# A decoder layer on eight cores: reordered first loads, smaller constant tables, last down steps in parts

## The chip, the cores and the metric

One Trainium2 chip, one program on its 8 cores, launched once. The metric is the device time in microseconds (us) of the slowest core. The cores do not talk to each other: each computes 64 of the 512 prompt tokens (plus the 30 tokens ahead of them, which the causal convolution needs) and one of the 8 sample sequences of 8 tokens. Each core reads all weights.

## What is computed

One layer, float32, model width 1024, hidden width 2816, in short:

```
mod = silu(c) @ w_ada + b_ada                        # 9 vectors of 1024: shift, scale, gate x 3
x = x + 0.5*gt1*swiglu(rmsnorm(x, g1)*(1+sc1)+sh1)   # w_ffn1_up, w_ffn1_down
proj = (rmsnorm(x, gm)*(1+scm)+shm) @ w_in           # a, g, p of 512 columns
u = a*sigmoid(g);  v = silu(layernorm(causal depthwise conv of u, width 31))
p = per group: (trailing mean over 2/4/8/16 - token) @ w_pool * scale
x = x + gtm*(concat(v, p) @ w_out)
x = x + 0.5*gt2*swiglu(rmsnorm(x, g2)*(1+sc2)+sh2)   # w_ffn2_up, w_ffn2_down
y = rmsnorm(x, g_final)                              # outputs: y and the last conv and pool inputs
```

## The kernel before, in words

**The stream.** All large weights are cut on the host into equal steps of 1 MB (128 partitions x 2048 float32) and laid out in the order in which they are used (`stream_steps`, `STEPS`). A step is one of these: `("ada", s, c, h)`, half h of the input rows of half c of modulation vector s; `("up", f, j, h)`, half of unit j (256 hidden columns, gate and value) of feed-forward f; `("down", f, j)`, the 256 rows of the down projection that unit j feeds; `("in", part, h)` and `("out", q)` of the mixer. There are 112 of them. The SP queue issues every one, in order, into 9 buffers (`w_raw`, L366); from the tenth on it first waits until TensorE has finished the step 9 places back (`step_done`).

**The arithmetic.** Products are made to float32 precision from rounded parts. ScalarE writes a rounded copy of a step (`w_hi`, L607, 6 buffers), VectorE writes what is left (`w_lo`, L813, over the raw buffer), and TensorE makes three products (L386, L389, L394): high by high, low by high, high by low. The activations are split in the same way (`hid_hi`, `hid_lo`, `hm_hi`, `hm_lo`). The ada steps are not split: TensorE multiplies raw weights with `cond` (L426). Their result is then rounded by ScalarE (`cond_hi`, L690), its rest is written by VectorE (`cond_rows`, L830), and TensorE adds the bias row to all tokens (L407) and hands the result out to the tokens (L439, `hand_out_mod`); ScalarE copies it to `mod` (L700).

**The head.** SP issues `vec` (small vectors and the conditioning), `rows_raw` (26 bias and gain rows of 512, twice, in 128 partitions) and `con` (constants, 621 columns), and then the stream, with `x` ahead of step 2. ScalarE makes silu of the conditioning from `vec` (L705), which TensorE needs for the first ada step. VectorE rounds the rows and the constants.

**The mixer.** TensorE turns the gated `u_tok` to channels by a matmul with a permutation matrix in `con` (`turn_in_order`, L532), which puts the 30 tokens ahead in front; ScalarE copies the result to `conv_ext` in two pieces (L751, L752), and VectorE multiplies the windows with the taps.

**The tail.** The stream ends with up(1,10,0), up(1,10,1), down(1,8), ada(8,1,0), ada(8,1,1), down(1,9), down(1,10). down(1,8) is an ordinary split step. The last two, `QUARTERED`, are loaded as four DMAs of 256 KB each (L364) and worked off by quarters (half c of the output columns, half k of the rows): ScalarE rounds (L616), VectorE takes the rest (L886), TensorE multiplies three times (L476, L477, L479). The second half (c = 1) of down(1,10) is not split, but multiplied as float32 (L484, `hid_whole`). The hidden values of unit 10 are turned after down(1,8). The rest of ada(8,1) is worked off in this order: ScalarE rounds (L690) right after ada(8,1,1), then come the quarters of down(1,9); VectorE takes the rest (L830) and then the quarters; TensorE hands out (L407, L439) and then multiplies down(1,9). Last come the gated residual (L905, L908), the final norm and two stores of y.

All waits are written out by hand with semaphores, and each engine works off its program in order.

Of the kernel before, what the change touches and what calls it, by code (L numbers as in the profile page):

```python
# [22 lines left out]
P = 128  # L23
# [45 lines left out]
def stream_steps():  # L69
# [23 lines left out]
QUARTERED = (("down", 1, FF_UNITS - 2), ("down", 1, FF_UNITS - 1))  # L93
# [10 lines left out]
LAST_ADA = AT["ada", N_MOD - 1, COLS - 1, 1]  # L104
LATE_UNITS = ((5, 0), (6, 0), (6, 1), (7, 0), (7, 1), (8, 0))
HANDED_OUT = {i + (2 if step[1:3] in LATE_UNITS else i != LAST_ADA): step[1:3]
# [4 lines left out]
TAKEN_UP = {i + is_split(i): unit for i, unit in HANDED_OUT.items() if i != LAST_ADA}  # L111
# [39 lines left out]
REST_ROW = 64  # L151
# [35 lines left out]
def trunk(nc, x_in, stream, vectors, row_vectors, w_pool, conv_state, pool_state, passed_in, consts, y_out, u_out,  # L187
          pool_out, passed_out):
    ctx = ExitStack()
    with ctx:  # L190
# [104 lines left out]
        def quarter_split(n, c):  # L295

            return n == 0 or c == 0
# [30 lines left out]
        def turn_released(n):  # L328

            special = {T_CONV: (ext_ready, 2), T_POOL: (pooled_ready, 1), T_POOL_MIX: (pool_mix_ready, GROUPS),  # L330
                       T_MEAN: (centred, 1), T_VAR: (ln_std, 1)}
            return special[n] if n in special else (turn_lo, rest_use(n) + 1)
# [13 lines left out]
        def _(sync):  # L346
            sync.dma_start(vec[:], vectors).then_inc(vec_in, 16)
            sync.dma_start(rows_raw[:], row_vectors).then_inc(rows_in, 16)
            sync.dma_start(con[:], consts).then_inc(con_in, 16)
            for i in range(N_STEPS):  # L350
                if i == 2:
# [7 lines left out]
                if STEPS[i] in QUARTERED:  # L359
# [13 lines left out]
        def _(pe):  # L373
# [31 lines left out]
            def row_everywhere(out, row, stop):  # L405

                return nc.tensor.matmul(out[0:TOKENS], onehot[:, row:row + 1].broadcast_to([P, TOKENS]),  # L407
                                        rows_split[:], start=True, stop=stop)
# [21 lines left out]
            def hand_out_mod(s, c):  # L430

                u = COLS * s + c
                if u == 0:
                    pe.wait_ge(rows_ready, 4)
# [29 lines left out]
            def down_in_quarters(n):  # L464
# [3 lines left out]
                for c in range(COLS):  # L468
                    out = acc[0:KEPT, c]
                    for k in range(2):  # L470
# [10 lines left out]
                        else:  # L481
                            pe.wait_ge(quarter_ready[n][2 * c + k], 16)
# [44 lines left out]
            def turn_in_order(use, tokens_in):  # L527
# [26 lines left out]
            for i, step in enumerate(STEPS):  # L554
# [19 lines left out]
                if step in (("ada", 3, 0, 1), ("down", 1, FF_UNITS - 3)):  # L574
                    turn_hidden(0 if kind == "ada" else 1, FF_UNITS - 1)
                if i == CONV_T_AT:
                    pe.wait_ge(u_ready, 1)
                    turn_in_order(T_CONV, u_tok)
# [21 lines left out]
        def _(act):  # L600
# [8 lines left out]
            def hi_quarters(n):  # L609

                act.wait_ge(step_done, SPLIT_STEPS[len(SPLIT_STEPS) + n - HI_SLOTS] + 1)
                for c in range(COLS):
                    for k in range(2):
                        if quarter_split(n, c):
                            act.wait_ge(quarter_ready[n][2 * c + k], 16)
# [70 lines left out]
            def hi_cond_rows(i, s, c):  # L686
                u = COLS * s + c
                act.wait_ge(step_done, i + 1)
                act.wait_ge(*((cond_rows_lo, u) if u else (rows_ready, 4)))
# [12 lines left out]

            act.wait_ge(vec_in, 16)
# [4 lines left out]
            for i, step in enumerate(STEPS):  # L708
# [4 lines left out]
                if kind == "ada":  # L713
# [5 lines left out]
                    if h == 1:  # L719
# [15 lines left out]
                if step in (("ada", 3, 0, 1), ("down", 1, FF_UNITS - 3)):  # L735
                    hi_hidden(0 if kind == "ada" else 1, FF_UNITS - 1)
# [11 lines left out]
                if i == CONV_T_AT:  # L748
                    act.wait_ge(turn_done, T_CONV + 1)
                    t = turned(T_CONV, CHUNKS, TOKENS)  # L750
                    nc.scalar.activation(conv_ext[:, :, 0:CONV_P], t[:, :, 0:CONV_P], ACT.Copy).then_inc(ext_ready, 1)  # L751
# [397 lines left out]
```

## Time and profile before

| | us |
|---|---|
| median of three runs | 376.08 (375.01 to 379.48) |
| the profiled execution | 375.51 |
| span of its slowest core (core 5) | 373.7 |
| spans of the eight cores | 369.1 to 373.7 |
| busy in that span: TensorE, VectorE, ScalarE | 306.9, 248.2, 207.7 |
| moved by DMA | 119.67 MB |

The span reaches from a core's first to its last instruction; the device time of the same execution is 1.8 us longer. The page of the profile is of the slowest core. In rows of the timeline the columns are the start and the duration in us, the engine, the line of the kernel, the operation, and what it writes and reads; "x4" says that four such instructions stand in the row; brackets tell how long the engine was idle before it and what released it. PE is TensorE, PEld its weight load, ACT is ScalarE, DVE is VectorE, SPq and ACTq are the DMA issues of SyncE and ScalarE.

### The profile page before, as it was taken

To read this page: it belongs to the slowest core of one execution; us is meant where nothing else is said; L and a number is where in the kernel's file an instruction comes from. 1 tells how busy PE (TensorE), PEld (TensorE's weight loads), DVE (VectorE), ACT (ScalarE), POOL (GpSimd) and SP (SyncE) were. 2 spreads that over 40 slices of the span, in tenths; PEclk is the share of its full clock that TensorE was granted. 3 is DMA by queue.
4 is the path that set the end of the run, shared out by engine and by line. 5 is a ranking of instruction groups with operands and counts; after the bars stand their busy time and mean duration, and the time that the engine had idled before them with its cause. 6 is when DMAs were issued, how large, how long until landed. Compare 5 with 4: busy or idle time off the path is not lost.

```text
span 373.7 us, 3692 instructions; the slowest of 8 cores (369.1 to 373.7 us)
## 1 busy us (share of the span) xinstructions
PE 306.9 (82%) x1378; PEld 167.2 (45%) x1378; DVE 248.2 (66%) x214; ACT 207.7 (56%) x230; POOL 2.1 (1%) x8
## 2 busy tenths in 40 slices
PE   0466559999999999745989976599999999989983
PEld 0011227665665666211546631354555555555541
DVE  2002527886877787311857898878988787768764
ACT  1063146775666666122477434495867777666653
POOL 0000000000000000000000000000000000000000
PEclk9998869999999999995899998999999999999998
DMA  7999999999999999999999999999999999999921
GB/s 183 332 333 329 338 345 338 353 339 340 345 306 338 347 340 340 344 345 349 340 330 333 349 337 331 331 350 331 348 340 335 345 346 339 326 351 336 292 101 32
DMA packets 18167, 119.67 MB, mean 320 GB/s; under 512 B 2199, under 2 KB 2327, under 8 KB 4070
## 3 DMA queue, kind: packets, MB, share of 16 engines
q1 hardware_dynamic: 17954, 119.07, 94.5%
q8 instruction: 11, 0.18, 0.2%
q0 software_dynamic: 112, 0.22, 0.2%
q10 hardware_dynamic: 84, 0.15, 0.1%
q14 instruction: 6, 0.05, 0.1%
HBM read 118.97 MB, written 0.52 MB: 320 GB/s over the span
## 4 chain that ended last, share of the span: by engine, by line
DMA 62%; PE 21%; DVE 8%; ACT 6%; issue 1%; SPq 1%; ACTq 0%
DMA w_raw<-stream 62%; DVE w_lo L813 6%; PE main L394 5%; ACT w_hi L607 5%; PE main L386 3%; PE main L389 3%; PE acc L394 2%; PE acc L386 2%; PE acc L389 2%; PE main L426 1%; SPq L366 1%; DVE taps L919 1%; DVE scaled L905 1%; PE acc L484 0%; PE acc L479 0%
## 5 line engine op out<-in xcount | busy, mean ns | idle before, releaser
L813 DVE TENSOR_TENSOR w_lo<-w_raw,w_hi 128x2048 fp32r<-128x2048 f32 x74 | 169.2, 2291 | 56.8 <-ACT w_hi L607 56.4
L607 ACT ACTIVATE w_hi<-w_raw 128x2048 fp32r<-128x2048 f32 x74 | 141.3, 1914 | 62.5 <-DMA w_raw<-stream 62.3
L386 PE MATMUL main<-w_hi,hm_hi 128*102 128x512 f32 (+1 forms) x200 | 80.1, 401 | 5.5 <-ACT w_hi L607 5.3
L389 PE MATMUL main<-w_hi,hm_lo 128*102 128x512 f32 (+1 forms) x200 | 79.3, 397 | 0.0
L426 PE MATMUL main<-w_raw,cond 128*32 128x512 f32 x288 | 45.6, 729 | 33.5 <-DMA w_raw<-stream 33.5
L394 PE MATMUL main<-w_lo,hm_hi 128*102 128x512 f32 (+1 forms) x200 | 56.9, 406 | 3.7 <-DVE w_lo L813 3.1
L386 PEld LDWEIGHTS main<-w_hi,hm_hi 128*102 128x102 f32 (+1 forms) x200 | 31.5, 157 | 25.5 <-issue 10.9
L394 PEld LDWEIGHTS main<-w_lo,hm_hi 128*102 128x102 f32 (+1 forms) x200 | 28.1, 155 | 29.8 <-DVE w_lo L813 20.5
L830 DVE SCALAR_TENSOR_TENSOR cond_rows<-main,con,cond_hi 128x512 fp32r<-128x512 f32 x18 | 13.5, 748 | 39.0 <-ACT cond_hi L690 39.0
L389 PEld LDWEIGHTS main<-w_hi,hm_lo 128*102 128x102 f32 (+1 forms) x200 | 31.6, 158 | 13.9
L690 ACT ACTIVATE cond_hi<-main 128x512 fp32r<-128x512 f32 x18 | 10.6, 590 | 37.7 <-PE main L426 37.7
L426 PEld LDWEIGHTS main<-w_raw,cond 128*32 128x32 f32 x288 | 7.0, 116 | 53.1 <-DMA w_raw<-stream 29.1
L386 PE MATMUL acc<-w_hi,hid_hi 128*102 128x512 f32 (+1 forms) x80 | 26.7, 416 | 4.6 <-ACT w_hi L607 4.6
L389 PE MATMUL acc<-w_hi,hid_lo 128*102 128x512 f32 (+1 forms) x80 | 25.5, 400 | 0.0
L394 PE MATMUL acc<-w_lo,hid_hi 128*102 128x512 f32 (+1 forms) x80 | 22.4, 402 | 1.1 <-DVE w_lo L813 0.9
L700 ACT ACTIVATE mod<-main 102x512 f32<-102x512 f32 x12 | 7.1, 590 | 19.9 <-PE main L439 19.9
L677 ACT ACTIVATE sil<-main 102x256 f32<-102x256 f32 (+1 forms) x22 | 8.4, 382 | 15.7 <-PE main L394 15.4
L386 PEld LDWEIGHTS acc<-w_hi,hid_hi 128*102 128x102 f32 (+1 forms) x80 | 11.5, 161 | 10.2 <-issue 6.6
L394 PEld LDWEIGHTS acc<-w_lo,hid_hi 128*102 128x102 f32 (+1 forms) x80 | 11.6, 155 | 9.9 <-DVE w_lo L813 5.5
L389 PEld LDWEIGHTS acc<-w_hi,hid_lo 128*102 128x102 f32 (+1 forms) x80 | 12.9, 161 | 6.4
L407 PE MATMUL main<-rows_split,onehot 128*102 128x512 f32 x18 | 9.1, 506 | 7.0 <-DVE cond_rows L830 7.0
L407 PEld LDWEIGHTS main<-rows_split,onehot 128*102 128x102 f32 x18 | 3.2, 180 | 21.9 <-DVE cond_rows L830 11.4
(97 smaller groups left out, 217.1 us busy)
## 6 DMA issues: line engine op xcount, KB each, us to landing
w_raw<-stream SPq DMA_DIRECT2D x110, 1024.0 KB, 22.9
w_raw<-stream SPq DMA_DIRECT2D x8, 256.0 KB, 18.7
x<-x_in SPq DMA_DIRECT2D x1, 448.0 KB, 13.1
con<-consts SPq DMA_DIRECT2D x1, 310.5 KB, 5.6
rows_raw<-row_vectors SPq DMA_DIRECT2D x1, 256.0 KB, 4.0
wp<-w_pool SPq DMA_DIRECT2D x1, 256.0 KB, 29.1
y_out<-hm SPq DMA_DIRECT2D x1, 144.0 KB
y_out<-hm ACTq DMA_DIRECT2D x1, 144.0 KB
```

What stands on the lines that cost most here:

```text
L366: sync.dma_start(w_raw[:, i % RAW_SLOTS], stream[i]).then_inc(raw_ready[i % RAW_SLOTS], 16)
L386: nc.tensor.matmul(out[c], x_hi[kk], hi[:, kk, cols], start=start and kk == 0, stop=False)
L389: nc.tensor.matmul(out[c], x_lo[kk], hi[:, kk, cols], start=False, stop=False)
L394: ins = nc.tensor.matmul(out[c], x_hi[kk], lo[:, kk, cols], start=False, stop=stop and kk == k - 1)
L407: return nc.tensor.matmul(out[0:TOKENS], onehot[:, row:row + 1].broadcast_to([P, TOKENS]), rows_split[:], start=True, stop=stop)
L426: ins = nc.tensor.matmul(out[STRIP * k:STRIP * (k + 1)], cond[:, KH * h + k], w[:, k], start=h == 0, stop=h == 1)
L607: nc.scalar.activation(w_hi[:, n % HI_SLOTS], w_raw[:, i % RAW_SLOTS], ACT.Copy).then_inc(w_hi_ready, 1)
L677: nc.scalar.activation(sil[0:m, n % 2], tile_of(STEPS[i])[0:m, 0:HID], ACT.Silu).then_inc(sil_ready, 1)
L690: nc.scalar.activation(cond_hi[:], tile_of(STEPS[i]), ACT.Copy).then_inc(cond_rows_hi, 1)
L700: nc.scalar.activation(mod_row(s)[0:TOKENS, c * BANK:(c + 1) * BANK], tile_of(("ada", s, c, 0))[0:TOKENS], ACT.Copy, scale=1.0 if s in SHI ...
L813: nc.vector.tensor_tensor(w_lo[:, i % RAW_SLOTS], w_raw[:, i % RAW_SLOTS], w_hi[:, n % HI_SLOTS].bitcast(F32), ALU.subtract).then_inc(w_lo ...
L830: nc.vector.scalar_tensor_tensor(cond_rows[:, u % 2], tile_of(("ada", s, c, 0)), con[:, C_REST:C_REST + 1], cond_hi[:].bitcast(F32), ALU.mult,
```

## The change

- SP issues step 0 of the stream first; `con` follows ahead of step 1. `vec` and `rows_raw` are issued by ScalarE, ahead of everything else on it.
- `rows_raw` has 64 partitions in place of 128 (rows at 0 and again at 32), and the row matmuls (L407) contract over 64 partitions. `con` shrinks from 621 to 420 columns: the permutation matrix goes, and the hand-out matrix is two columns that VectorE spreads to 102 in three copies in place of one.
- The causal transposition becomes four plain transposes; ScalarE puts the pieces into place with three copies in place of two, the third scaled by a constant that is 0 on core 0 and 1 on the others.
- The tail's order becomes up(1,10,0), up(1,10,1), ada(8,1,0), down(1,8), ada(8,1,1), down(1,9), down(1,10). down(1,8) is still loaded by one DMA, but it is rounded, subtracted and multiplied by quarters. down(1,9) is still split whole, down(1,10) by half.
- The hidden values of unit 10 are turned after ada(8,1,0). The rounding of ada(8,1)'s rows stands between the two halves of down(1,9) on ScalarE and on VectorE, and TensorE hands the result out after down(1,9), ahead of down(1,10).

```diff
@@ stream_steps
             if j >= 2:
+                if f and j == FF_UNITS - 1:
+                    out.append(between[0])
                 out.append(("down", f, j - 2))
-        return out + between + [("down", f, FF_UNITS - 2), ("down", f, FF_UNITS - 1)]
+        return out + between[f:] + [("down", f, FF_UNITS - 2), ("down", f, FF_UNITS - 1)]
...
-QUARTERED = (("down", 1, FF_UNITS - 2), ("down", 1, FF_UNITS - 1))
+QUARTERED = tuple(("down", 1, FF_UNITS - n) for n in (3, 2, 1))
+LOADED_WHOLE = 1
...
-REST_ROW = 64
+REST_ROW = 32
+ROW_PARTS = 2 * REST_ROW
...
-C_PERM = C_WINDOWS + GROUPS * KEPT
-C_IDENT = C_PERM + TOKENS
+C_IDENT = C_WINDOWS + GROUPS * KEPT
 C_HAND_OUT = C_IDENT + TOKENS
-C_REST = C_HAND_OUT + TOKENS
-C_ALL = C_REST + 1
+C_REST = C_HAND_OUT + 2
+C_HALO = C_REST + 1
+C_ALL = C_HALO + 1
@@ sync
-            sync.dma_start(vec[:], vectors).then_inc(vec_in, 16)
-            sync.dma_start(rows_raw[:], row_vectors).then_inc(rows_in, 16)
-            sync.dma_start(con[:], consts).then_inc(con_in, 16)
             for i in range(N_STEPS):
+                if i == 1:
+                    sync.dma_start(con[:], consts).then_inc(con_in, 16)
                 if i == 2:
                     sync.dma_start(x[0:X_ROWS], x_in).then_inc(x_in_sem, 16)
...
-                if STEPS[i] in QUARTERED:
+                if STEPS[i] in QUARTERED[LOADED_WHOLE:]:
@@ tensor
+            def turn_tokens(use, tokens_in):
...
-                    ins = nc.tensor.matmul(out[:, c], tokens_in[0:TOKENS, c * P:(c + 1) * P],
-                                           con[0:TOKENS, C_PERM:C_PERM + TOKENS], start=True, stop=True)
+                    ins = nc.tensor.transpose(out[:, c], tokens_in[0:TOKENS, c * P:(c + 1) * P],
+                                              con[0:TOKENS, C_IDENT:C_IDENT + TOKENS])
...
-                if step in (("ada", 3, 0, 1), ("down", 1, FF_UNITS - 3)):
-                    turn_hidden(0 if kind == "ada" else 1, FF_UNITS - 1)
+                if step in (("ada", 3, 0, 1), ("ada", 8, 1, 0)):
+                    turn_hidden(int(step[1] == 8), FF_UNITS - 1)
@@ scalar
+            act.dma_start(vec[:], vectors).then_inc(vec_in, 16)
+            act.dma_start(rows_raw[0:ROW_PARTS], row_vectors).then_inc(rows_in, 16)
...
-                if step in QUARTERED:
+                if step in (QUARTERED[0], QUARTERED[2]):
                     hi_quarters(QUARTERED.index(step))
-                    if step == QUARTERED[0]:
-                        copy_mod(N_MOD - 1, COLS - 1)
+                if step == QUARTERED[1]:
+                    hi_quarters(1, [0])
+                    hi_cond_rows(i - 1, N_MOD - 1, COLS - 1)
+                    hi_quarters(1, [1])
+                if step == QUARTERED[2]:
+                    copy_mod(N_MOD - 1, COLS - 1)
@@ vector
-            nc.vector.tensor_copy(hand_out[:], con[:, C_HAND_OUT:C_REST]).then_inc(rows_ready, 1)
+            for first, end, r in ((0, OWN, 0), (OWN, KEPT, 1), (KEPT, TOKENS, 0)):
+                nc.vector.tensor_copy(hand_out[:, first:end], con[:, C_HAND_OUT + r:C_HAND_OUT + r + 1].broadcast_to(
+                    [P, end - first])).then_inc(rows_ready, 1)
...
-                if step in QUARTERED:
+                if step in (QUARTERED[0], QUARTERED[2]):
                     lo_quarters(QUARTERED.index(step))
+                if step == QUARTERED[1]:
+                    lo_quarters(1, [0])
+                    lo_cond_rows(N_MOD - 1, COLS - 1)
+                    lo_quarters(1, [1])
```

## Rows read from the trace of the kernel before

**Rows 1.** The page: GB/s in 40 slices; below it the chain's shares by line.

```profile
GB/s 183 332 333 329 338 345 338 353 339 340 345 306 338 347 340 340 344 345 349 340 330 333 349 337 331 331 350 331 348 340 335 345 346 339 326 351 336 292 101 32
...
DMA w_raw<-stream 62%; DVE w_lo L813 6%; PE main L394 5%; ACT w_hi L607 5%; PE main L386 3%; PE main L389 3%; PE acc L394 2%; PE acc L386 2%; PE acc L389 2%; PE main L426 1%; SPq L366 1%; DVE taps L919 1%; DVE scaled L905 1%; PE acc L484 0%; PE acc L479 0%
```

**Rows 2.** Busy time by stretch: us, engines' busy us, PEclk, DMA share, GB/s.

```profile
2.00:5.00 3.00, 0.00 (x0) 0.00 (x0) 0.17 (x1) 0.72 (x2) 0.00 (x0) 1.00 0.88 150
5.00:10.00 5.00, 0.00 (x0) 0.00 (x0) 1.74 (x5) 0.00 (x0) 0.00 (x0) 1.00 0.94 287
320.00:350.00 30.00, 28.29 (x119) 15.31 (x118) 22.86 (x16) 20.00 (x16) 0.00 (x0) 1.00 1.00 332
358.00:362.00 4.00, 2.50 (x18) 1.03 (x11) 2.33 (x5) 2.80 (x6) 0.00 (x0) 1.00 0.12 47
```

**Rows 3.** The DMA view, issues: count, KB each, us to landing.

```profile
con<-consts SPq DMA_DIRECT2D x1, 310.5 KB, 5.6
...
rows_raw<-row_vectors SPq DMA_DIRECT2D x1, 256.0 KB, 4.0
...
vec<-vectors SPq DMA_DIRECT2D x1, 78.0 KB, 1.8
```

**Rows 4.** Timeline of the head: start us, us, engine line op, tiles, count.

```profile
0.75 0.38 SPq L347 DMA_DIRECT2D vec<-vectors  x1
...
2.11 0.90 SPq L366 DMA_DIRECT2D w_raw<-stream  x2
```

**Rows 5.** Waits from 285 to 352 us, the longest group.

```profile
ACT w_hi L607 <- DMA w_raw<-stream: 18.5, 17, 2.6
```

**Rows 6.** Timeline of the tail, slowest core (5).

```profile
351.71 1.92 ACT L607 ACTIVATE w_hi<-w_raw 128x2048 fp32r<-128x2048 f32 x1 [1.54 <-DMA w_raw<-stream]
...
353.74 0.38 ACT L677 ACTIVATE sil<-main 72x256 f32<-72x256 f32 x1
...
355.87 0.41 DVE L894 TENSOR_TENSOR hidden<-main,sil 72x256 f32<-72x256 f32 x1
...
357.21 1.92 PE L426 MATMUL main<-w_raw,cond 128*32 128x512 f32 x16
...
359.20 0.60 ACT L690 ACTIVATE cond_hi<-main 128x512 fp32r<-128x512 f32 x1 [1.59 <-PE main L426]
...
359.70 2.18 ACT L616 ACTIVATE w_hi<-w_raw 128x512 fp32r<-128x512 f32 x4
...
359.83 0.75 DVE L830 SCALAR_TENSOR_TENSOR cond_rows<-main,con,cond_hi 128x512 fp32r<-128x512 f32 x1 [1.67 <-ACT cond_hi L690]
...
360.50 3.71 DVE L886 TENSOR_TENSOR w_lo<-w_raw,w_hi 128x512 fp32r<-128x512 f32 x6
...
360.64 0.50 PE L407 MATMUL main<-rows_split,onehot 128*102 128x512 f32 x1 [1.50 <-DVE cond_rows L830]
...
361.22 0.39 PE L476 MATMUL acc<-w_hi,hid_hi 128*72 128x512 f32 x1
...
365.38 1.88 PE L484 MATMUL acc<-w_raw,hid_whole 128*72 128x512 f32 x4
...
367.30 0.69 DVE L905 TENSOR_TENSOR scaled<-acc,mod 72x512 f32<-72x512 f32 x1 [0.31 <-PE acc L484]
```

**Rows 7.** Timeline of ACT in the tail of core 2.

```profile
347.83 1.92 ACT L607 ACTIVATE w_hi<-w_raw 128x2048 fp32r<-128x2048 f32 x1 [1.12 <-DMA w_raw<-stream]
...
357.10 1.23 ACT L616 ACTIVATE w_hi<-w_raw 128x512 fp32r<-128x512 f32 x2 [0.15 <-DMA w_raw<-stream]
```

**Rows 8.** Timeline of the mixer: the causal transposition and its copy.

```profile
209.28 1.14 PE L532 MATMUL turn<-con,u_tok 102*128 102x102 f32 x8 [0.78 <-DVE u_tok L975]
...
210.46 0.49 ACT L751 ACTIVATE conv_ext<-turn 128x376 f32<-128x376 f32 x1 [1.82 <-PE turn L532]
```

**Rows 9.** Busy time by stretch, early, columns as in rows 2.

```profile
26.00:29.00 3.00, 0.52 (x2) 0.25 (x2) 0.75 (x1) 1.63 (x3) 0.00 (x0) 1.00 0.99 333
30.00:33.00 3.00, 3.00 (x13) 0.45 (x9) 0.75 (x1) 1.53 (x3) 0.00 (x0) 0.50 0.96 330
```

More of the change, by code:

```diff
@@ L101 @@
 LAST_OF_FFN1, LAST_OF_MIXER = AT["down", 0, FF_UNITS - 1], AT["out", len(OUT_PAIRS) - 1]
-LAST_ADA = AT["ada", N_MOD - 1, COLS - 1, 1]
 LATE_UNITS = ((5, 0), (6, 0), (6, 1), (7, 0), (7, 1), (8, 0))
-HANDED_OUT = {i + (2 if step[1:3] in LATE_UNITS else i != LAST_ADA): step[1:3]
+HANDED_OUT = {i + (2 if step[1:3] in LATE_UNITS else 1): step[1:3]
               for i, step in enumerate(STEPS) if step[0] == "ada" and step[3] == 1}
 ROWS_LO_AT = {i + (step[1:3] == (6, 0)): step[1:3] for i, step in enumerate(STEPS) if step[0] == "ada" and step[3] == 1}
-TAKEN_UP = {i + is_split(i): unit for i, unit in HANDED_OUT.items() if i != LAST_ADA}
+TAKEN_UP = {i + is_split(i): unit for i, unit in HANDED_OUT.items() if unit != (N_MOD - 1, COLS - 1)}
 SPLIT_STEPS = [i for i in range(N_STEPS) if is_split(i)]
@@ L405, in row_everywhere @@
             def row_everywhere(out, row, stop):
-                return nc.tensor.matmul(out[0:TOKENS], onehot[:, row:row + 1].broadcast_to([P, TOKENS]),
-                                        rows_split[:], start=True, stop=stop)
+                return nc.tensor.matmul(out[0:TOKENS], onehot[0:ROW_PARTS, row:row + 1].broadcast_to([ROW_PARTS, TOKENS]),
+                                        rows_split[0:ROW_PARTS], start=True, stop=stop)
             def gain_row(n, c):
@@ L718, in _ @@
                         root(0)
-                    if h == 1:
+                    if h == 1 and (s, c) != (N_MOD - 1, COLS - 1):
                         hi_cond_rows(i, s, c)
@@ L734, in _ @@
                         hi_hidden(step[1], step[2] - 1)
-                if step in (("ada", 3, 0, 1), ("down", 1, FF_UNITS - 3)):
-                    hi_hidden(0 if kind == "ada" else 1, FF_UNITS - 1)
-                if step in QUARTERED:
+                if step in (("ada", 3, 0, 1), ("ada", 8, 1, 0)):
+                    hi_hidden(int(step[1] == 8), FF_UNITS - 1)
+                if step in (QUARTERED[0], QUARTERED[2]):
                     hi_quarters(QUARTERED.index(step))
-                    if step == QUARTERED[0]:
-                        copy_mod(N_MOD - 1, COLS - 1)
+                if step == QUARTERED[1]:
[4 more added lines that the diff above has]
+                    copy_mod(N_MOD - 1, COLS - 1)
                 if step == ("down", 0, FF_UNITS - 1):
@@ L875, in lo_hidden, with lo_quarters @@
                                         ALU.subtract).then_inc(turn_lo, 1)
-            def lo_quarters(n):
-                done = 4 * n
-                for c in range(COLS):
+            def lo_quarters(n, halves=range(COLS)):
+                done = 4 * n + 2 * halves[0]
+                for c in halves:
                     for k in range(2):
@@ L952, in _ @@
                     split_to(i + LEAD)
-                if i in ROWS_LO_AT:
+                if i in ROWS_LO_AT and ROWS_LO_AT[i] != (N_MOD - 1, COLS - 1):
                     lo_cond_rows(*ROWS_LO_AT[i])
@@ L1079, in constants @@
             c[t, C_WINDOWS + g * KEPT + t] -= np.float32(1)
-    for t in range(KEPT):
-        c[t, C_PERM + HALO + t] = 1
-    if core:
-        for t in range(HALO):
-            c[KEPT + t, C_PERM + t] = 1
+    c[:, C_HALO] = core > 0
     for t in range(TOKENS):
         c[t, C_IDENT + t] = 1
-        r = 1 if OWN <= t < KEPT else 0
+    for r in range(2):
         for first in range(0, P, STRIP):
-            c[first + r, C_HAND_OUT + t] = -1
-            c[first + 2 + r, C_HAND_OUT + t] = 1
+            c[first + r, C_HAND_OUT + r] = -1
+            c[first + 2 + r, C_HAND_OUT + r] = 1
     c[np.arange(P) % STRIP >= 2, C_REST] = 1
@@ L1103 @@
     rows = np.concatenate([a["b_ada"].reshape(-1, BANK)] + gains)
-    row_vectors = np.zeros((P, BANK), np.float32)
+    row_vectors = np.zeros((ROW_PARTS, BANK), np.float32)
     row_vectors[0:ROWS] = rows
```

45 lines of the change are left out of this document (26 added, 19 removed).

## The prediction

> **What bounds the kernel.** I read the page's slices and chain first, then busy time by stretch, the waits, and last the timelines of head and tail. The slices show that the transfers run at 330 to 350 GB/s from the second slice to about the 36th, and the chain lies for 62% in the landing of stream steps [rows 1]. The stretch from 320 to 350 us gives the steady figures: DMA share 1.00, 332 GB/s [rows 2], so a step of 1.049 MB takes 3.16 us. From 285 us on ScalarE, the first engine to touch a step, waits 17 times for a landing, 18.5 us in all [rows 5]. So compute is ahead of the stream before the tail, and whatever brings the landings forward brings the tail forward by as much. In the tail it is the other way round: down(1,8) is taken up at 351.71, and at 358 to 362 the DMA share is 0.12, while TensorE's last matmuls end at 365.38 + 1.88 = 367.26 and the span at 373.7 [rows 2, 6]. What follows the landing of down(1,8), call it L, is a fixed chain of compute: 15.55 us to the last matmul, 22.0 to the end. So there are two places where time can be won: how early L comes, and how long the chain after it is.
>
> **The head.** Bytes: `con` goes from 621 to 420 columns, 310.5 to 210 KB, and the rows from 256 to 128 KB [rows 3]. That is 228.5 KB, or 234 thousand bytes less per core. At the steady 332 GB/s it is worth 0.7 us. But these transfers are slow where they stand: from 2 to 5 us the DMA share is 0.88 and only 150 GB/s move [rows 2]; at that pace 234 thousand bytes are 1.6 us. Order: SP issues its first DMA at 0.75 and its first stream step at 2.11 [rows 4], so step 0 is issued 1.36 us earlier. These are not won by themselves, as the engines moved the vectors meanwhile, which still must be moved. What the order can give is that large pieces fill the slow first microseconds. The bound above for all of it: from 2 to 10 us 450 + 1435 = 1885 thousand bytes move, where 332 GB/s would give 2656, so 771 thousand are missing, 2.3 us. The bound below is nothing (the start-up loss simply stays, and the few bytes drown in the unevenness of the engines); the bytes alone give 0.7. I take **1.4 us**, a little under the 1.6 at the measured pace, as part of the slowness is a start-up that step 0 will now meet.
>
> The main page of the Trainium skill (Trainium Kernel Development and Optimization, on its rules for DMA) says that DMAs from the SP and ACT queues run on the same 16 engines, and that issuing from several only saves issue time. By that rule the second queue brings no bandwidth, and the head would be worth the 0.7 us of the bytes.
>
> Other edits of the head, each at nothing: ScalarE's two issues (0.4 us each, like SP's) stand ahead of silu, which needs `vec` in any case; its landing took 1.8 us [rows 3] and may take some us more beside step 0, but step 0 itself must land before TensorE can start. If that cover were gone, the first steps would be late by that much, with nine buffers to absorb it. Three short copies for `hand_out` in place of one lie on VectorE, which is busy 1.74 of the 5 us there [rows 2]. On SP, `con` and step 0 change places, nothing waits.
>
> **The mixer.** Eight matmul passes of 1.14 us for the transposition become four transposes, at best a saving of 1.14 and at worst nothing; the third ScalarE copy costs at most the 0.49 of the first [rows 8]. So VectorE's windows start between 0.7 us earlier and 0.5 later. The engines still wait for landings after that [rows 5], so I count nothing.
>
> **The tail, from L = 0.** L is the fifth landing from the end, now of ada(8,1,0); I give all times after it. Known, with 351.71 subtracted [rows 6]: up(1,10,1) ends on TensorE at 2.0; the two ada steps run without a gap at 5.5, so both had landed by about 6; four quarters take ScalarE 2.18 (0.52 apart, 0.62 one), six take VectorE 3.71 (0.61 apart); 18 matmuls of quarters run from 361.22 to 365.38, 0.23 each, 0.69 a quarter; the four float32 ones take 1.88, two ada steps 1.92, the hand-out 361.22 - 360.64 = 0.58.
> - Removed: TensorE's idle time of 1.5 us between the ada steps and the hand-out. Also, VectorE no longer makes the whole rest of down(1,8) ahead of unit 10's hidden values, which came at 4.2; they come at about 2.9.
> - ada(8,1,0) runs from 2.0 to 3.0, the turn of unit 10 to 3.5, its rounded copy to 3.85 on ScalarE, its rest and `hid_whole` on VectorE to 4.5.
> - down(1,8) now lands one step later, at 2.6 to 3.2 (four steps in the 10.3 us that the DMA is busy after L, or the steady 3.16); the bound above is the 5.5 just named. ScalarE's quarters end at 4.5, 5.0, 5.5, 6.0; VectorE's at 5.2, 5.8, 6.4, 7.0; TensorE ends at 7.3.
> - ada(8,1,1) to 8.25. It was done at 7.4 before, so TensorE is 0.85 behind here.
> - down(1,9), first half: rounded by 8.5 on ScalarE even if its quarters land as late as 7.1 and 7.9, VectorE by 9.2, TensorE by 9.5. Then the rows of ada(8,1): ScalarE 8.5 to 9.1, VectorE 9.15 to 9.9. The added order puts them behind two landings, and behind them wait the second half's rounding and rest: VectorE at 10.5 and 11.15. TensorE ends down(1,9) at 11.4.
> - Hand-out to 12.0, first half of down(1,10) to 13.4, the float32 half to 15.2. ScalarE's copy to `mod` lies beside it.
>
> With earlier quarters VectorE sets the pace less and the end is 15.0. Against 15.55 the tail gains 0.3 to 0.6; I take **0.4**. What follows the last matmul (6.4 us) is not changed.
>
> **Sum.** The profiled execution took 375.51, span 373.7. 373.7 - 1.4 - 0.4 = 371.9, and 375.51 - 1.8 = 373.7. The median of the three runs is 0.57 above that execution, so the forecast against 376.08 is **374.3 us**. A measurement of this kernel can tell about 2%, 7.5 us, from no change; all cases below lie within it.
>
> **Rivals.**
> - *The head gives only its bytes* (0.7), the tail 0.4: 376.08 - 1.1 = 375.0. For it: the same engines serve both queues, DMA share was already 0.88 while the small tables moved. Against: they moved at less than half the pace. Chance 0.25.
> - *The head recovers all that is missing* (2.3) and the tail its 0.6: 373.2. For it: step 0's long pieces keep the engines busy from the first moment. Against: start-up is not free. Chance 0.15.
> - *Slower: the rows of ada(8,1) are held up by a landing.* Place: ScalarE's wait for the second quarter of down(1,9), which now stands ahead of L690. In core 2 the third quarter landed at 357.10, L + 9.3 [rows 7]. If the second lands at 9.5, its rounding ends at 10.1, the rows' rest at 11.45, VectorE's second half at 12.7, TensorE has down(1,9) at 13.0 and the end at 16.8: 1.25 longer. With the bytes' 0.7 alone that is 376.6. It costs from a landing at about 8.2 on, and turns the sum against a head of 0.7 from about 8.9. Against it: in core 5 four quarters were rounded from 8.0 on without a wait. Chance 0.12.
> - *The change of order does nothing for the stream* (start-up as long, fewer bytes lost in unevenness), tail 0.4: 375.7. Chance 0.08.
> - *TensorE's clock falls in the tail.* From 26 to 29 us TensorE was busy 0.52 of 3 us, and from 30 to 33 its granted clock was 0.50, 1.2 GHz [rows 9]. At 359.1 to 360.6 it was idle for 1.5 us and did not fall; the new gaps are shorter. One such stretch of 3 us would cost about 1.5 us: 375.8. Chance 0.02.
>
> My own case keeps 0.38. The page TensorE: Matmul & The Clock Gate of the Trainium skill (on the HAM clock gate) says likewise that idleness throttles TensorE to 1.2 GHz; by it the last rival would need longer gaps than I find.
>
> **Range and chances.** From the highest case below (373.2) less the spread of the runs, 372.3, to the slower one, 376.8. Faster by over 2%: 0.02; slower by over 2%: 0.02, for something that no row shows; within: 0.96.
>
> **What would show it.** Head: the rate from 2 to 5 us well above 150 GB/s, TensorE's first matmuls before 8 us, where 5 to 10 us held none [rows 2], and ScalarE's take-up of the last whole split step (up(1,10,1)) some 1.4 us earlier. Tail: from the landing of ada(8,1,0) to the last matmul about 15.1 us, no gap of 1.5 us ahead of the hand-out, VectorE's quarters of down(1,8) ending at L + 7. Wrong: if VectorE or ScalarE is seen waiting for a landing between the halves of down(1,9), or if the rate of the whole stream differs, as a change of 1% there is 3.5 us, more than all terms here.

## The result and the profile after

The changed kernel takes 378.57 us (median of 20 runs, 376.21 to 392.66), the kernel before 377.36 us (median of 20, 375.01 to 386.37). The ratio is **1.0042, with a 95% interval of 1.0022 to 1.0062**: slower by 0.4%, where 0.5% faster was forecast. The measured median lies above the range of 372.3 to 376.8. Medians can include runs in which one die ran slower as a whole; ratios and means below leave these out. For a closer look at small differences I also use the mean of the eight cores' spans, averaged over the runs of a kernel ("mean span"), and the mean granted clock in the same way; the standard error of the mean span is 0.1 to 0.3 us. Chips differ by several us in it, so only kernels of one chip are compared.

The page of the changed kernel (core 7, span 377.0), with TensorE's busy time, the granted clock in 40 slices, the chain by line, and two groups:

```profile
PE 323.4 (86%) x1374; PEld 173.1 (46%) x1374; DVE 247.8 (66%) x219; ACT 206.2 (55%) x234; POOL 2.1 (1%) x8
...
PEclk9999659999999999967899968679899999999999
...
DMA w_raw<-stream 38%; PE main L404 10%; PE main L396 7%; PE main L399 7%; DVE w_lo L831 6%; ACT w_hi L617 5%; PE acc L399 3%; PE acc L396 3%; PE acc L404 3%; PE main L436 3%; DVE v L944 1%; DVE taps L937 1%; PE turn L559 1%; PE acc L489 1%; DVE scaled L923 1%
...
L617 ACT ACTIVATE w_hi<-w_raw 128x2048 fp32r<-128x2048 f32 x73 | 137.4, 1912 | 36.9 <-DMA w_raw<-stream 36.6
...
L436 PE MATMUL main<-w_raw,cond 128*32 128x512 f32 x288 | 51.5, 814 | 25.2 <-DMA w_raw<-stream 16.2
```

TensorE is busy 323.4 us, where it was 306.9, though it has four matmul instructions fewer. The ada matmuls (now L436) take 814 ns each where they took 729. The clock shows more 5s to 8s than the same line of the kernel before did (core 5), whose rows of the same two groups were:

```profile
PEclk9998869999999999995899998999999999999998
...
L607 ACT ACTIVATE w_hi<-w_raw 128x2048 fp32r<-128x2048 f32 x74 | 141.3, 1914 | 62.5 <-DMA w_raw<-stream 62.3
...
L426 PE MATMUL main<-w_raw,cond 128*32 128x512 f32 x288 | 45.6, 729 | 33.5 <-DMA w_raw<-stream 33.5
```

And the chain, which lay for 62% in landings [rows 1], lies there for 38%, with 41% on TensorE, which had 21%: ScalarE's waits for landings fell from 62.3 to 36.6 us in all. TensorE got slower and moved into the bound's place. The mean granted clock is 0.923; the profiled execution of before had 0.927 to 0.957 on its cores.

The head did what it was meant to. By stretch, columns as in rows 2:

```profile
2.00:5.00 3.00, 0.00 (x0) 0.00 (x0) 0.00 (x0) 1.11 (x1) 0.00 (x0) 1.00 0.90 236
5.00:10.00 5.00, 1.04 (x8) 0.20 (x8) 0.90 (x4) 0.22 (x1) 0.00 (x0) 1.00 1.02 265
320.00:350.00 30.00, 29.92 (x134) 17.83 (x133) 25.17 (x19) 19.70 (x18) 0.00 (x0) 1.00 0.99 329
```

From 2 to 5 us 236 GB/s move in place of 150, the steady rate is 329 where it was 332 [rows 2]. The timeline of the head:

```profile
0.75 0.39 SPq L376 DMA_DIRECT2D w_raw<-stream  x1
0.75 0.42 ACTq L713 DMA_DIRECT2D vec<-vectors  x1
...
8.48 0.22 ACT L717 ACTIVATE cond<-vec 128x16 f32<-128x16 f32 x1 [5.37 <-DMA vec<-vectors]
...
8.96 1.93 PE L436 MATMUL main<-w_raw,cond 128*32 128x512 f32 x8 [8.96 <-DVE cond L950]
```

The vectors, which were taken up at 2.58, are taken up at 8.48: on their own queue beside step 0 they come almost 6 us later. TensorE still starts at 8.96, which was 10.50, but it is now the vectors that it waits for last (`cond`).

The tail (core 7):

```profile
356.88 0.38 ACT L687 ACTIVATE sil<-main 72x256 f32<-72x256 f32 x1 [4.50 <-PE main L404]
...
362.33 1.06 PE L436 MATMUL main<-w_raw,cond 128*32 128x512 f32 x8
...
363.47 0.60 ACT L700 ACTIVATE cond_hi<-main 128x512 fp32r<-128x512 f32 x1 [1.78 <-PE main L436]
...
366.26 0.40 PE L489 MATMUL acc<-w_lo,hid_hi 128*72 128x512 f32 x1
...
366.59 0.47 PE L417 MATMUL main<-rows_split,onehot 64*102 64x512 f32 x1
...
366.99 0.47 PE L449 MATMUL main<-cond_rows,hand_out 128*102 128x512 f32 x1
...
367.30 0.39 PE L486 MATMUL acc<-w_hi,hid_hi 128*72 128x512 f32 x1
...
368.69 1.88 PE L494 MATMUL acc<-w_raw,hid_whole 128*72 128x512 f32 x4
```

Ada(8,1,1) is at 362.33, its rows are rounded at 363.47 behind the first half of down(1,9), and no gap of 1.5 us stands ahead of the hand-out (L417). But from the activation at 356.88 (TensorE just done with up(1,10,1)) to the last matmul, 368.69 + 1.88, it is 13.69 us; from 353.74 to 367.26 [rows 6] it was 13.52.

The trace of the clock shows the place best. Around the norm of the second feed-forward TensorE has no work of its own, and `stay_awake` puts filler matmuls there (a row matmul into an unused tile). Of the kernel before:

```profile
256.80 2.10 PE L407 MATMUL g_ps<-rows_split,onehot 128*102 128x512 f32 x8
...
260.44 1.62 PE L407 MATMUL g_ps<-rows_split,onehot 128*102 128x512 f32 x6
...
261.89 0.39 PE L386 MATMUL main<-w_hi,hm_hi 128*72 128x512 f32 x1
...
262.12 0.40 PE L389 MATMUL main<-w_hi,hm_lo 128*72 128x512 f32 x1
```

And the same place in the kernel after:

```profile
261.29 2.09 PE L417 MATMUL g_ps<-rows_split,onehot 64*102 64x512 f32 x8
...
265.05 1.63 PE L417 MATMUL g_ps<-rows_split,onehot 64*102 64x512 f32 x6
...
266.60 0.70 PE L396 MATMUL main<-w_hi,hm_hi 128*72 128x512 f32 x1
...
267.10 0.63 PE L399 MATMUL main<-w_hi,hm_lo 128*72 128x512 f32 x1
```

The fillers are as many (8 and 6), take as long (2.09 and 1.63 us), and follow equally dense work. One thing differs in the rows: 128\*102 became 64\*102, the contraction (the rows that a matmul sums over) runs over 64 partitions. The data are not fewer: in either kernel only 52 partitions hold rows, and the others of the 128 held zeros. In the first kernel the stream's matmuls that follow are 0.23 us apart, at 2.4 GHz; in the second they start 0.43 to 0.50 apart, at 1.2 GHz.

The fillers are not all that changed. The bias rows of the ada results go through the same 64 partitions, and there the rows show a second cost, at full clock. Here is one such matmul (L417) with the hand-out behind it in run 9, which is the changed kernel again (core 0, granted clock 1.00 from 268 to 273 us):

```profile
271.17 0.16 PEld L417 LDWEIGHTS main<-rows_split,onehot 64*102 64x102 f32 x1 [0.41 <-issue]
271.17 0.47 PE L417 MATMUL main<-rows_split,onehot 64*102 64x512 f32 x1
271.57 0.16 PEld L449 LDWEIGHTS main<-cond_rows,hand_out 128*102 128x102 f32 x1 [0.24 <-issue]
271.57 0.48 PE L449 MATMUL main<-cond_rows,hand_out 128*102 128x512 f32 x1
...
271.89 0.40 PE L396 MATMUL main<-w_hi,hm_hi 128*72 128x512 f32 x1
```

And in run 10, the same kernel with these matmuls over 128 partitions (core 0, granted clock 1.00 from 265 to 269 us):

```profile
267.29 0.17 PEld L417 LDWEIGHTS main<-rows_split,onehot 128*102 128x102 f32 x1
267.52 0.39 PE L417 MATMUL main<-rows_split,onehot 128*102 128x512 f32 x1
267.52 0.17 PEld L449 LDWEIGHTS main<-cond_rows,hand_out 128*102 128x102 f32 x1
...
267.75 0.39 PE L449 MATMUL main<-cond_rows,hand_out 128*102 128x512 f32 x1
...
267.97 0.39 PE L396 MATMUL main<-w_hi,hm_hi 128*72 128x512 f32 x1
```

Over 128 partitions the weight load starts 0.23 us ahead of its matmul, beside the matmul before it; over 64 it starts with its matmul. The load of the hand-out behind it starts with the matmul ahead over 128 partitions (267.52), and over 64 only when that one is ending (271.57). From L417 to the stream's next matmul it is 0.72 us in place of 0.45.

### The profile page after: what moved, and what is told of

Read it like the earlier page. It is cut to its first block, busy times and chain, and to the rows that moved or that the text cites. A ratio compares the mean times of both kernels' runs of the same rounds, so it can differ in the third digit from the quotient of the medians.

```text
span 377.0 us, 3694 instructions; the slowest of 8 cores (372.5 to 377.0 us)
## 1 busy us (share of the span) xinstructions
PE 323.4 (86%) x1374; PEld 173.1 (46%) x1374; DVE 247.8 (66%) x219; ACT 206.2 (55%) x234; POOL 2.1 (1%) x8
## 4 chain that ended last, share of the span: by engine, by line
PE 41%; DMA 38%; DVE 11%; ACT 6%; issue 2%; SPq 1%; ACTq 0%; DVEq 0%
DMA w_raw<-stream 38%; PE main L404 10%; PE main L396 7%; PE main L399 7%; DVE w_lo L831 6%; ACT w_hi L617 5%; PE acc L399 3%; PE acc L396 3%; PE acc L404 3%; PE main L436 3%; DVE v L944 1%; DVE taps L937 1%; PE turn L559 1%; PE acc L489 1%; DVE scaled L923 1%
## 5 line engine op out<-in xcount | busy, mean ns | idle before, releaser
L831 DVE TENSOR_TENSOR w_lo<-w_raw,w_hi 128x2048 fp32r<-128x2048 f32 x73 | 165.3, 2289 | 53.3 <-ACT w_hi L617 53.2
L617 ACT ACTIVATE w_hi<-w_raw 128x2048 fp32r<-128x2048 f32 x73 | 137.4, 1912 | 36.9 <-DMA w_raw<-stream 36.6
L396 PE MATMUL main<-w_hi,hm_hi 128*102 128x512 f32 (+1 forms) x200 | 81.4, 407 | 4.2 <-ACT w_hi L617 4.1
L399 PE MATMUL main<-w_hi,hm_lo 128*102 128x512 f32 (+1 forms) x200 | 80.4, 402 | 0.0
L436 PE MATMUL main<-w_raw,cond 128*32 128x512 f32 x288 | 51.5, 814 | 25.2 <-DMA w_raw<-stream 16.2
L404 PEld LDWEIGHTS main<-w_lo,hm_hi 128*102 128x102 f32 (+1 forms) x200 | 29.3, 158 | 27.9 <-DVE w_lo L831 16.7
L396 PE MATMUL acc<-w_hi,hid_hi 128*102 128x512 f32 (+1 forms) x76 | 25.6, 419 | 4.8 <-ACT w_hi L617 4.8
L436 PEld LDWEIGHTS main<-w_raw,cond 128*32 128x32 f32 x288 | 7.4, 126 | 44.8 <-DMA w_raw<-stream 22.0
L404 PE MATMUL acc<-w_lo,hid_hi 128*102 128x512 f32 (+1 forms) x76 | 21.1, 400 | 0.6 <-DVE w_lo L831 0.4
L417 PEld LDWEIGHTS main<-rows_split,onehot 64*102 64x102 f32 x18 | 3.3, 183 | 19.7 <-issue 10.3
L653 ACT ACTIVATE hm<-x 102x512 f32<-102x512 f32 (+1 forms) x8 | 5.0, 627 | 13.2 <-DVE x L926 13.2
```

The costliest lines, as they stand in the source:

```text
L396: nc.tensor.matmul(out[c], x_hi[kk], hi[:, kk, cols], start=start and kk == 0, stop=False)
L399: nc.tensor.matmul(out[c], x_lo[kk], hi[:, kk, cols], start=False, stop=False)
L404: ins = nc.tensor.matmul(out[c], x_hi[kk], lo[:, kk, cols], start=False, stop=stop and kk == k - 1)
L436: ins = nc.tensor.matmul(out[STRIP * k:STRIP * (k + 1)], cond[:, KH * h + k], w[:, k], start=h == 0, stop=h == 1)
L617: nc.scalar.activation(w_hi[:, n % HI_SLOTS], w_raw[:, i % RAW_SLOTS], ACT.Copy).then_inc(w_hi_ready, 1)
L653: nc.scalar.activation(hm[0:m, cols], x[0:m, cols], ACT.Square, accum_out=stats[0:m, b, n:n + 1]).then_inc(sq_done, 1)
```

## The experiments

**Theory A: the row matmuls over 64 partitions let TensorE's clock fall.** It was put to the test first for the fillers alone (A1), later for all row matmuls (A2). Rivals: B, the new tail costs the time; C, the late vectors undo the gain of the head. That the 64 partitions cost time by their weight loads, as shown above, was not tested apart. The first four ran on one chip, where the kernel before had a mean span of 373.32 and a mean clock of 0.941.

**1. Fillers over 128 partitions again.** There are 28 of them, 14 around each of two norms. The 64 added partitions hold zeros, written by VectorE.

```diff
                 for _ in range(n):
-                    row_everywhere(g_ps, 0, True)
+                    nc.tensor.matmul(g_ps[0:TOKENS], onehot[:, 0:1].broadcast_to([P, TOKENS]), rows_split[:],
+                                     start=True, stop=True)
...
+            nc.vector.memset(rows_split[ROW_PARTS:].bitcast(F32), 0.0).then_inc(rows_ready, 1)
```

> The changed kernel, but the 14 and 20-odd filler matmuls that keep TensorE awake around the norms (stay_awake) contract over 128 partitions again (64 of them zero) in place of 64. Theory A (the 64-partition fillers let TensorE's clock fall, TensorE then lags behind the stream into the tail): mean granted clock of the cores back from about 0.923 to about 0.94, the half-clock stretch near 260 us gone on most cores, and 1.5 to 3 us less than the changed kernel, that is a ratio to the kernel before of 0.995 to 1.000. Theory B (the new order of the tail costs the time): clock may move, but the ratio stays at 1.003 to 1.006. Theory C (the vectors on the second queue arrive late and the head gives nothing): ratio stays at 1.003 to 1.006.

Measured: ratio 0.9989 (0.9965 to 1.0014), mean span 372.84, clock 0.927. The stretch near 260 us is whole again. The expected ratio came, but the clock only rose a little, so the fillers are not all of it. (Run 3, on the same chip, has fillers over 64 partitions and the old tail, and a mean span of 373.42.)

**2. The reverse in the kernel before.**

```diff
                 for _ in range(n):
-                    row_everywhere(g_ps, 0, True)
+                    nc.tensor.matmul(g_ps[0:TOKENS], onehot[0:64, 0:1].broadcast_to([64, TOKENS]), rows_split[0:64],
+                                     start=True, stop=True)
```

> The kernel before, with one edit: the filler matmuls contract over 64 partitions in place of 128. Theory A: this edit alone makes the kernel before slower, ratio 1.004 to 1.010, with a mean granted clock near 0.923 and a half-clock stretch after the norm near 260 us. Theories B and C: ratio 1.000 within 0.002.

Measured: ratio 1.0009 (0.9985 to 1.0034), mean span 373.49, clock 0.934. The clock moved the way theory A said, by 0.007. The time did not: the ratio is the one that the rivals expected, and 0.17 us of mean span is within the error. In the kernel before, fillers over 64 partitions alone cost nothing that can be seen. One row of each kernel, the stretch from 254 to 275 us; first the kernel before (core 0), then run 2 (core 0):

```profile
254.00:275.00 21.00, 19.96 (x101) 11.64 (x90) 17.99 (x19) 16.86 (x22) 0.00 (x0) 1.00 1.00 332
```

```profile
254.00:275.00 21.00, 20.14 (x92) 11.38 (x91) 15.92 (x18) 13.71 (x18) 0.00 (x0) 0.92 1.00 343
```

and the kernel after (core 0), then run 1 (core 4):

```profile
254.00:275.00 21.00, 20.15 (x84) 10.97 (x81) 16.23 (x18) 14.48 (x18) 0.00 (x0) 0.84 1.00 337
```

```profile
254.00:275.00 21.00, 19.96 (x98) 11.19 (x91) 18.47 (x20) 16.05 (x21) 0.00 (x0) 1.00 1.00 346
```

The granted clock is 1.00 with fillers over 128 partitions in either kernel; with 64 it is 0.92 in the kernel before and 0.84 in the changed one (0.84 to 1.00 over the cores of both). Over all profiles of this study, 34 of 40 cores had a stretch at half clock there in the five kernels with 64-partition fillers, and none of 72 in the nine kernels with 128.

**3 and 4. The tail.** Run 3 is the changed kernel with the whole tail of before, run 4 the kernel before with the whole new tail. The core of the edit, off in run 3 and on in run 4:

```diff
+                if f and j == FF_UNITS - 1:
+                    out.append(between[0])
...
-QUARTERED = (("down", 1, FF_UNITS - 2), ("down", 1, FF_UNITS - 1))
+QUARTERED = tuple(("down", 1, FF_UNITS - n) for n in (3, 2, 1))
```

> The changed kernel with the tail of the kernel before (order of steps, down(1,8) whole, rows of ada(8,1) ahead of down(1,9)). Theory A: the lag of TensorE stays, ratio 1.003 to 1.007. Theory B: the loss is in the tail, ratio 0.996 (the 1 us that the head brings at 50 to 100 MB). Theory C: ratio 1.003 to 1.006.

> The kernel before with the new tail alone (order, quarters of down(1,8), rows of ada(8,1) between the halves of down(1,9)). Theory A: the tail is 0 to 0.5 us shorter, as TensorE is not behind: ratio 0.998 to 1.001. Theory B: ratio 1.003 to 1.007. Theory C: as theory A.

Measured: run 3 1.0016 (0.999 to 1.0042), mean span 373.42, clock 0.922; run 4 1.0008 (0.9982 to 1.0035), mean span 373.36, clock 0.941. Run 3 is a little under theory A's 1.003 to 1.007, which its interval reaches; B's 0.996 lies outside of it. Run 4 is as A and C expected; B's 1.003 is only just inside its interval. Neither kernel gains by either tail beyond the intervals, so B falls as the cause, and so does the 0.4 us I gave the new one (run 6 says the same). The timeline of run 4 (core 0):

```profile
354.70 0.38 ACT L686 ACTIVATE sil<-main 72x256 f32<-72x256 f32 x1 [3.57 <-PE main L403]
...
364.09 0.39 PE L488 MATMUL acc<-w_lo,hid_hi 128*72 128x512 f32 x1
...
364.77 0.40 PE L485 MATMUL acc<-w_hi,hid_hi 128*72 128x512 f32 x1
...
366.15 1.88 PE L493 MATMUL acc<-w_raw,hid_whole 128*72 128x512 f32 x4
```

From the activation at 354.70 to the last matmul at 368.03 it is 13.33 us, and 13.33 to 13.37 on seven of the eight cores. On the eighth (core 6) it is 14.57: there ScalarE waits 1.59 us for the second quarter of down(1,9), and the rows of ada(8,1) behind it are rounded only at 358.60. In the profiled execution of before it is 12.9 to 13.6, mean 13.20. The new order is no shorter.

**5 and 7. All row matmuls.** Run 5 gives all of them in the changed kernel, bias and gain rows too, 128 partitions; run 7 gives all of them in the kernel before 64, with its loads as they were. Of the 128 or 64 partitions 52 hold rows in all of these. These and runs 6 and 8 ran on a second chip (before: mean span 377.48, clock 0.935).

```diff
 run 5
-                return nc.tensor.matmul(out[0:TOKENS], onehot[0:ROW_PARTS, row:row + 1].broadcast_to([ROW_PARTS, TOKENS]),
-                                        rows_split[0:ROW_PARTS], start=True, stop=stop)
+                return nc.tensor.matmul(out[0:TOKENS], onehot[:, row:row + 1].broadcast_to([P, TOKENS]),
+                                        rows_split[:], start=True, stop=stop)
 run 7
-REST_ROW = 64
+REST_ROW = 32
...
-                return nc.tensor.matmul(out[0:TOKENS], onehot[:, row:row + 1].broadcast_to([P, TOKENS]),
-                                        rows_split[:], start=True, stop=stop)
+                return nc.tensor.matmul(out[0:TOKENS], onehot[0:64, row:row + 1].broadcast_to([64, TOKENS]),
+                                        rows_split[0:64], start=True, stop=stop)
```

> The changed kernel, but every row matmul (18 bias rows, 8 gain rows and the fillers) contracts over 128 partitions again, 64 of them zero. Theory A2 (all 64-partition row matmuls, not the fillers alone, weigh on TensorE's clock): mean granted clock 0.937 to 0.941, mean span of the cores 371.5 to 372.5 us, ratio 0.993 to 0.998. Rival A1 (only the fillers matter, the rest of the lost clock comes from the shorter transposition or from the shifted head): clock and time as in the run with 128-partition fillers, 0.927 and 372.8 us.

> The kernel before with one edit: the rest rows stand at partition 32 in place of 64 and every row matmul, fillers among them, contracts over 64 partitions. The loads are unchanged. Theory A2: mean granted clock 0.921 to 0.928 in place of 0.941, mean span 0.5 to 1.5 us longer. Rival A1: clock 0.934 as with the fillers alone.

Measured: run 5 **0.9959** (0.9921 to 0.9996), mean span 375.59, clock 0.938. Run 7 **1.0066** (1.0039 to 1.0093), mean span 378.83, clock 0.921. Both came as theory A2 expected: an edit that moves not one byte less or more over DMA makes the changed kernel faster than the kernel before, and the kernel before slower. So the 64 partitions are the cause. Whether they cost it by the clock is less sure: run 7 lowers the clock by 0.014 where run 2 lowered it by 0.007 at no visible cost, but run 7 also has the weight loads of the bias and gain rows, which run 2 has not.

**6. Run 5 with the tail of before** (the edit of run 3 on top of run 5).

> As the run before it, with the tail of the kernel before as well. If the new tail is worth its 0.4 us once TensorE does not lag, this is 0.2 to 0.6 us slower than the run before it. If the new tail costs time in itself, it is faster by 0.5 us or more.

Measured: 0.9957 (0.992 to 0.9995), mean span 375.60 where run 5 has 375.59. With the row matmuls over 128 partitions, too, the two tails are equal to what can be seen; neither expectation came. In the profiles, from the activation of up(1,10,1) to the last matmul, the new tail takes 13.34 us (mean of eight cores) and the old one 13.10.

**8. The transposition alone,** in the kernel before, with its three copies by ScalarE.

```diff
-                    ins = nc.tensor.matmul(out[:, c], tokens_in[0:TOKENS, c * P:(c + 1) * P],
-                                           con[0:TOKENS, C_PERM:C_PERM + TOKENS], start=True, stop=True)
+                    ins = nc.tensor.transpose(out[:, c], tokens_in[0:TOKENS, c * P:(c + 1) * P],
+                                              con[0:TOKENS, C_IDENT:C_IDENT + TOKENS])
```

> The kernel before with one edit: the causal transposition as four transposes and three copies, as in the changed kernel. Theory A2: clock 0.941 and time as before. Rival A1 (the transposes are what the clock misses): clock 0.930 to 0.936, with longer half-clock stretches near 220 us.

Measured: 1.0017 (0.9987 to 1.0048), mean span 377.48 as before, clock 0.936. It neither costs nor gains.

**9 and 10. The changed kernel and run 5's kernel once more, side by side** on a third chip (before: mean span 371.89, clock 0.941). No edit against the kernel after and against run 5.

> The changed kernel once more, unedited, on the same chip as the next three. Both theories: ratio 1.002 to 1.006, mean granted clock near 0.922.

> The changed kernel with all row matmuls over 128 partitions, once more. If its gain holds on another chip: ratio 0.993 to 0.998, clock near 0.94, mean span 2 to 3 us under the changed kernel.

Measured: run 9 1.0014 (0.9996 to 1.0032), mean span 372.85, clock 0.925, a ratio just under the expected 1.002; run 10 0.9968 (0.9944 to 0.9993), mean span 370.20, clock 0.940. The difference is **2.65 us** of mean span by this edit alone, with a standard error of 0.24. The pages of run 9 (core 1, span 374.7) and run 10 (core 6, span 373.4):

```profile
PE 319.7 (85%) x1374; PEld 174.3 (47%) x1374; DVE 247.9 (66%) x219; ACT 206.2 (55%) x234; POOL 2.1 (1%) x8
...
PEclk9998689999999999955989958679899999999997
```

```profile
PE 313.2 (84%) x1374; PEld 171.8 (46%) x1374; DVE 248.2 (66%) x220; ACT 205.9 (55%) x234; POOL 2.1 (1%) x8
...
PEclk9999679999999999857899967769999999999998
```

Around the norm after the first feed-forward the clock has 5, 5 in run 9 and 8, 5, 7 in run 10, and in run 9 an 8 stands near 265 us, where run 10 has 9s. TensorE is busy 6.5 us more for the same matmuls, and 11.3 more in the mean over the eight cores (319.0 against 307.7). An estimate of the clock's part: over the eight cores these two profiles have a mean clock of 0.921 and 0.941 and mean spans of 373.4 and 369.9 us. The share of the clock that was not granted, times the span, is 29.5 and 21.8 us, so the clock explains 7.7 of the 11.3 us at most (if TensorE was busy all the while), and 3.6 or more come from elsewhere. The weight loads are what the rows show there. In run 9 TensorE sits idle ahead of all 18 hand-outs (core 1, 5.0 us in all) with nothing to wait for; in run 10 it never does. How much of the 2.65 us comes from either is open.

**11 and 12. The head.** Run 11 is run 10's kernel with all issues in the old order, so that only the bytes are saved. Run 12 is the kernel before with the new order of issues alone.

```diff
 run 12
-            sync.dma_start(vec[:], vectors).then_inc(vec_in, 16)
-            sync.dma_start(rows_raw[:], row_vectors).then_inc(rows_in, 16)
-            sync.dma_start(con[:], consts).then_inc(con_in, 16)
             for i in range(N_STEPS):
+                if i == 1:
+                    sync.dma_start(con[:], consts).then_inc(con_in, 16)
...
+            act.dma_start(vec[:], vectors).then_inc(vec_in, 16)
+            act.dma_start(rows_raw[:], row_vectors).then_inc(rows_in, 16)
```

> As the run before it, but the vectors, rows and constants (in their smaller form) are issued by SP ahead of the stream again, so that only the bytes are saved. If order and bytes share the head's gain of 1.3 us evenly: mean span 0.5 to 0.8 us over the run before it, first megabyte landed at 9 us. If the bytes give all of it: no difference. If the order gives all of it: the mean span is that of the kernel before.

> The kernel before with the new order of issues alone: step 0 first, constants ahead of step 1, vectors and rows (all 128 partitions) on ScalarE's queue. If order and bytes share the gain: 0.5 to 0.8 us under the kernel before. If the bytes give all: no difference. If the late landing of the vectors weighs on TensorE: clock under 0.94 and no gain.

Measured: run 11 0.9996 (0.996 to 1.0033), mean span 371.60, 0.3 under before with a standard error of 0.35; run 12 **0.9967** (0.9942 to 0.9992), mean span 370.47, 1.4 under before, clock 0.942. So the order gives the head's gain, and the bytes (with the new tail) nothing that stands clear of the error. The order here is step 0 first and the small tables on ScalarE's queue, both at once. By stretch, run 11 and then run 12:

```profile
2.00:5.00 3.00, 0.00 (x0) 0.00 (x0) 0.17 (x1) 0.72 (x2) 0.00 (x0) 1.00 0.88 135
5.00:10.00 5.00, 0.27 (x4) 0.23 (x8) 1.78 (x7) 0.00 (x0) 0.00 (x0) 1.00 1.04 319
```

```profile
2.00:5.00 3.00, 0.00 (x0) 0.00 (x0) 0.00 (x0) 1.01 (x1) 0.00 (x0) 1.00 0.99 258
5.00:10.00 5.00, 1.25 (x8) 0.20 (x8) 0.18 (x1) 0.22 (x1) 0.00 (x0) 1.00 0.96 246
```

The smaller tables in their old place still move at 135 GB/s; with step 0 first it is 258, at full size. And in run 12

```profile
8.28 0.22 ACT L706 ACTIVATE cond<-vec 128x16 f32<-128x16 f32 x1 [5.27 <-DMA vec<-vectors]
...
8.76 1.94 PE L425 MATMUL main<-w_raw,cond 128*32 128x512 f32 x8 [8.76 <-DVE cond L933]
```

the vectors are just as late as in the changed kernel (8.28), at a clock of 0.942 and with the full gain. Theory C falls.

## Why the prediction was wrong, step by step

- **The step that failed** is a term that the sum does not have. The rows' move to 64 partitions was counted in bytes; the matmuls over these rows, fillers among them, were put at nothing, and without a reason. They cost 2.65 us of mean span in the changed kernel (runs 9 and 10), and 1.35 in the kernel before (run 7), by two ways that the runs do not part. One is TensorE's clock: 0.925 in place of 0.940 (runs 9 and 10), 0.921 in place of 0.935 (run 7). The other is the weight loads, which no longer lie beside the matmul ahead. The second can be read by itself in the tail, where the granted clock is 1.00: from up(1,10,1) to the last matmul the changed kernel takes 13.67 to 13.71 us on all cores, run 10 13.32 to 13.36. In the timeline above, 366.26 to 367.30 is 1.04 us for a quarter's last matmul and the two of the hand-out; in run 4, 364.09 to 364.77, it is 0.68. There are 18 such bias rows; ahead of 8 of them TensorE waits for VectorE in any case (run 9, core 1).
- **The clock rival** had a chance of 0.02 because I looked for idle gaps, and in the tail only. It did not come true as it stands: in the tail the clock did not fall (1.00 from 360 to 371 us on the slowest core). The Trainium skill, page TensorE: Matmul & The Clock Gate, section on the HAM clock gate, explains the clock by how busy the engine has been; here the fall near 260 us came after fillers as many and as long as before (34 of 40 cores against none of 72). Busy time in the rows was not enough to foresee it. The name `stay_awake`, called with 8 and 6 matmuls around each norm, stood in the kernel; an edit that passes through such a function should have been priced from both sides.
- **The head, 1.4 us:** the size was right (1.4 for the order in run 12; 1.7 and 1.9 for the changed kernel with rows over 128 partitions, runs 10 and 5, where head and tail together were forecast at 1.8), but it was right by luck, as the parts were not. I wrote that the earlier issues "are not won by themselves" and took the 1.4 from the bytes at their measured pace; the order gave 1.4, and the bytes 0.3 with an error of 0.35. The rival built on the bytes alone falls: order and queue together brought the rate from 2 to 5 us from 135 to 258 GB/s. Beside that rival stood a rule of the Trainium skill (Trainium Kernel Development and Optimization, Key Constraints): issuing from several queues only saves issue time. Run 12 does not contradict it, as it may be the order alone that gave the gain; which of the two did it was not tried apart.
- **The vectors on ScalarE's queue:** "some us more" were 5.9. The cover held but for some tenths: step 0 landed 7.5 us after its issue at 0.75, the vectors 7.7, and TensorE's first matmul came half a us after them. It came earlier than before all the same, though at 8.96, not before 8.
- **The mixer at nothing:** right (run 8).
- **The tail, 0.4 us:** not there. My walk gave 15.2 - 2.0 = 13.2 us from up(1,10,1) to the last matmul; run 4 has 13.33, so the walk was good to 0.15. The mistake is what it was set against: 13.52, that of the slowest core, where the mean over the cores is 13.20. The gap of 1.5 us that went was replaced by waits for quarters and by the hand-out standing behind down(1,9).
- **The slower rival** (rows held up by a landing): on the slowest core of the changed kernel ScalarE took the quarters of down(1,8) and the first half of down(1,9) in one go without a wait, and no core of that profile has the delay. On core 6 of run 4 it did occur: the second quarter came late by 1.59 us, and the tail took 14.57 us in place of 13.34, 1.23 more, where the rival said 1.25. That core was not the slowest, so the kernel's time does not show it.
- **The base:** 376.08 was the median of three runs; over 20 it is 377.36. Of the 4.3 us between forecast and median, 1.3 are this; the rest is 3 us, nearly the 2.65 of the 64 partitions.

What beats both kernels: the changed kernel with its row matmuls over 128 partitions, half of them zeros, 0.9959 and 0.9968 on two chips. The kernel before with the new order of issues alone is level with it (0.9967).

## What to carry to other kernels

Where TensorE has gaps and works near its limit, the shape of its small matmuls is part of every edit: look for those that are there to keep the clock up, and at the weight loads around the others. Here a row matmul over half of the partitions saved no time, let the clock fall and could cost 0.35 us more where it stands between full ones, and padding with zeros was enough to have both back. Put the first large transfer ahead of the small tables if the engines can wait for the tables; and set a forecast of a chain against its mean over all cores, not against the slowest one.

## What the runs showed of the hardware

- The granted clock moved here with the contraction of the matmuls, while TensorE was busy as long. Fillers of the same count and the same durations over 64 partitions: a stretch at 1.2 GHz after them in 34 of 40 cores; over 128 partitions, in the changed kernels half of them zeros: in none of 72. The mean clock falls in steps: on one chip 0.941 (all at 128), 0.934 (fillers at 64); in the changed kernel 0.923 (all at 64), 0.927 (fillers at 128), 0.938 to 0.940 (all at 128). A second chip has 0.935 for the kernel before and 0.921 with all at 64. Why the bias and gain rows weigh more than the fillers on the mean clock is open, and so is how much of the time the clock costs: 0.007 of it cost nothing visible in run 2.
- The weight load of a 64-partition row matmul between 128-partition ones, and that of the matmul behind it, started later than at 128 partitions, where they lie beside the matmul ahead: 1.04 us for a group of three that takes 0.68 at 128 partitions, both at a granted clock of 1.00.
- A 78 KB transfer on a second queue beside 1 MB ones of the stream landed 7.7 us after its issue (7.5 in run 12), where alone and first it had landed after 1.8 us [rows 3].
- The same kernel has a mean span of 371.9, 373.3 and 377.5 us on three chips, a wider spread than any effect here.
